# Two expert tables laid side by side: one indirect transfer per step in place of two

## The chip, the cores and the metric

The kernel runs on one core of a Trainium2 chip. The metric is device time in microseconds, the median of several runs of the whole program. The core has TensorE (matmuls), VectorE, ScalarE, GpSimd and SyncE, each with its own instruction stream, and 16 DMA engines that they share.

## The reference, cut to what matters

Three transformer blocks run over 256 tokens of width 1024; the first two also carry, or read, a context of 256 tokens. Each block mixes tokens (attention and other branches) and then applies a layer of experts, 16,384 of them, each one row of a "down" table and one row of an "up" table (1024 float32 numbers each, 4 KB). For every token 8 heads choose 16 experts each, so 128:

```python
def one(args):                       # a block of 128 tokens
    hh, ee, gg = args                # tokens, chosen experts, gates (softmax over 16)
    a = jnp.einsum("tkd,td->tk", peer_down[ee], hh)
    act = (gg * jax.nn.gelu(a)).astype(hh.dtype)
    return jnp.einsum("tk,tkd->td", act, peer_up[ee])
```

Which experts a token takes is known only when its scores have been sorted. Eight blocks of 128 tokens go through this layer in all: four (two of x, two of context) in the first block, two in each of the others, the last with tables of its own and the exact gelu.

## The kernel before, in words

All five engines walk the same list of stages (`Walk.main`); each class (`Vector`, `Tensor`, `Scalar`, `Pool`, `Sync`) issues its own share of each stage, and semaphores tie them. The program is written out flat, so the order on each engine is fixed by the walk.

The expert layer is `gather`. Its tokens lie on the 128 partitions; step s takes one of the 128 choices of a tile of 128 tokens. GpSimd fetches the chosen rows with an indirect DMA, one row per partition, from a column of indices (`fetch`, L3073). In a step s it fetches 128 down rows (0.5 MB) into one of five buffers (ND), and 128 up rows into one of five others (NU), for the step u = s - LAG, eighteen steps earlier. At the end, when only up rows are left, they take turns in the down buffers as well (`down_place`, `up_place`).

VectorE multiplies the down rows with the tokens (in PSUM as HP) and sums along the row in the same instruction: `self.stt(d, d, 1.0, K.HP, M, M, ..., accum=K.AA[...])`, 128x1024. After each group of 16 steps (GK) ScalarE applies gelu to the 16 sums, VectorE multiplies with the 16 gates (GT), and then, step by step, ScalarE writes a diagonal matrix with the weight of each token (`dg`, four buffers). TensorE multiplies that diagonal with the up rows and accumulates in PSUM. In the first of each two tiles it does both halves of 512 columns (`ap`, `av`); in the second it does the first half and VectorE adds the other half (`K.av`, 128x512). A float32 matmul shows as two records in the trace. At the end of a tile `fold` adds the sums, times a row of modulation, to the tokens.

A down buffer is free again when VectorE has read it, an up buffer when TensorE (and, in second tiles, VectorE) has. GpSimd waits for that before it issues the next transfer into it, and it issues in order: down of s, up of u, down of s + 1.

`weave` runs `gather` as the front and another list of stages as the back: after each step it lets the back run as many units as a rate allows (`RATE0` to `RATE2`). In the first gathering (four tiles) these are the queries and top-k choices of the next tiles (`query`, `peer_first`, `peer_pick`), the context's mixing with its attention and gates, and then the x mixing of the second block. In the second and third (two tiles each) they are queries and top-k, and in the second the projection of the third block (`z_block`). The weights for them come over SyncE's queue. A unit stands on each engine between two steps of the gather, so whatever a unit waits for holds the steps behind it on that engine.

A gather can begin when the first indices are known (semaphore `routed`); the gates follow from the same `peer_pick`, a few operations later. The memory for the ten row buffers, the diagonals, the sums (AA) and weights (AW) lies in one arena (`memory`); 8192 bytes per partition are set aside for the descriptors of GpSimd's DMAs.

Of the kernel before, what the change touches and what calls it, by code (L numbers as in the profile page):

```python
# [14 lines left out]
D = 1024  # L15
# [67 lines left out]
ND = NU = 5  # L83
GK = 16
LAG = GK + 2
# [48 lines left out]
class Walk:  # L134
# [3 lines left out]
    def __init__(self, e, K):  # L138
# [9 lines left out]
        self.base, self.shared, self.gathers = 0, 0, 0  # L148
# [338 lines left out]
    def gather(self, tiles, tables, gelu, rows):  # L487
# [6 lines left out]
    def down_place(self, s):  # L494

        x = self.base + LAG // 2 * self.gathers + s
        return self.K.ds[x % ND], (self.S.down_in[x % ND], 16 * (x // ND + 1))

    def up_place(self, u, total):

        i = u - (total - LAG)
        if i < 0 or i % 2 == 0:
            x = self.base - LAG // 2 * self.gathers + (u if i < 0 else total - LAG + i // 2)
            return self.K.us[x % NU], (self.S.up_in[x % NU], 16 * (x // NU + 1))
        return self.down_place(total + i // 2)
# [76 lines left out]
    def main(self):  # L582
# [6 lines left out]
        tables, gelu, gelu2 = (A["peer_down"], A["peer_up"]), ACT.Gelu_apprx_tanh, ACT.Gelu  # L589
# [128 lines left out]
        self.weave(self.gather([0, 1, 2, 3], tables, gelu, [(0, 0, 5), (0, 0, 5), (0, 1, 5), (0, 1, 5)]),  # L718
# [35 lines left out]
        def queries_then_second(queries):  # L754
# [8 lines left out]
            yield ("after", NEXT + LAG - 4)  # L763
            self.second_vectors()
            yield ("after", NEXT + LAG + 2)
# [5 lines left out]
        self.weave(self.gather([0, 1], tables, gelu, [(1, 0, 5), (1, 0, 5)]), queries_then_second(queries), RATE1, done=done)  # L771
# [65 lines left out]
        self.weave(self.gather([0, 1], (A["peer_u_2"], A["peer_v_2"]), gelu2, [(2, 0, 5), (2, 0, 5)]),  # L837
# [48 lines left out]
class Vector(Walk):  # L886
# [414 lines left out]
    def peer_pick(self, l, t, m, ha, hb, meanwhile=None):  # L1301
# [38 lines left out]
        self.tt(gt, gt, m["s8b"][:, hs].unsqueeze(2).to_broadcast([128, n, 16]), M)  # L1340
# [7 lines left out]
    def gather(self, tiles, tables, gelu, rows):  # L1348
# [3 lines left out]
        for s in range(total + LAG):  # L1352
            n, k = divmod(s, NEXT)
            yield (tiles[n], k // 32) if s < total and k % 32 == 0 else None
            if s < total:
                c = base + s
                if k == 0:
                    self.wait_ge(*self.next(S.row_in_psum))
                d, there = self.down_place(s)
                self.wait_ge(*there)  # L1360
                self.stt(d, d, 1.0, K.HP, M, M, inc=self.inc(S.down), free=True, accum=K.AA[n % 2][:, k:k + 1])
            if s >= GK + 1 and (s - 1) % GK == 0 and s - 1 <= total:
                n_, g = divmod((s - 1) // GK - 1, NEXT // GK)
                ks = slice(GK * g, GK * g + GK)
                self.wait_ge(*self.next(S.activated))
                w = K.AW[n_ % 2]
                self.tt(w[:, ks], w[:, ks], K.GT[:, tiles[n_], ks], M, inc=self.inc(S.weighted), free=True)
                self.weighted = self.own()
            u = s - LAG
            if u >= 0:  # L1370
                n, k = divmod(u, NEXT)
                c = base + u
                w = K.AW[n % 2][:, k:k + 1]
                buf, there = self.up_place(u, total)
                if n % 2:
                    self.wait_ge(*there)
                    if k % GK == 0:
                        self.wait_ge(*self.weighted)
                src = buf[:, 512:1024]
                if n % 2 and self.halves(u):  # L1380
                    self.wait_ge(S.up_vector, self.halves(u))
                if n % 2 == 0:
                    pass
                elif k == 0:
                    self.wait_ge(S.tile_done, c // NEXT)
                    self.ts(K.av, src, w, None, M, None, inc=self.inc(S.up_vector), free=True)
                else:
                    self.stt(K.av, src, w, K.av, M, AD, inc=self.inc(S.up_vector), free=True)
# [6 lines left out]
        self.gathers += 1  # L1395

    def fold(self, t, c, n0, gr, g_in):
# [298 lines left out]
class Tensor(Walk):  # L1696
# [438 lines left out]
    def gather(self, tiles, tables, gelu, rows):  # L2135
# [3 lines left out]
        for s in range(total + LAG):  # L2139
# [3 lines left out]
            if u >= 0:  # L2143
# [3 lines left out]
                buf, there = self.up_place(u, total)  # L2147
                self.wait_ge(*there)
                if k == 0 and c:
                    self.wait_ge(S.sum_read, c // NEXT)  # L2150
                ins = self.mm(K.ap, K.dg[c % 4], buf[:, 0:512], k == 0, k == NEXT - 1)
                if n % 2 == 0:
                    ins = self.mm(K.av, K.dg[c % 4], buf[:, 512:1024], k == 0, k == NEXT - 1)
                ins.then_inc(*self.inc(S.up_tensor))
        self.base += total
        self.gathers += 1
# [300 lines left out]
class Scalar(Walk):  # L2457
# [327 lines left out]
    def gather(self, tiles, tables, gelu, rows):  # L2785
# [3 lines left out]
        for s in range(total + LAG):  # L2789
            n, k = divmod(s, NEXT)  # L2790
            yield (tiles[n], k // 32) if s < total and k % 32 == 0 else None
            if s >= GK and s % GK == 0 and s <= total:
                n_, g = divmod(s // GK - 1, NEXT // GK)
                ks = slice(GK * g, GK * g + GK)
                self.wait_ge(S.down, base + s)
# [658 lines left out]
```

## Time and profile before

| what | value |
|---|---|
| median of 3 runs | 4179.11 us (4178.96 to 4184.13) |
| profiled execution, span from first to last instruction | 4362.9 us |
| instructions | 35889 |
| busy: PE, DVE, ACT, POOL | 3358.4, 2577.2, 816.5, 2040.9 us |
| moved by the DMA engines | 1330.31 MB, mean 305 GB/s |
| of these by GpSimd's queue (q0) | 1141.10 MB, 69.3% of 16 engines' span |

The profile takes one execution; its span is longer than the runs that are timed without it. In it PE is TensorE, DVE VectorE, ACT ScalarE, POOL GpSimd and SP SyncE; L906 is line 906 of the kernel, often that of a helper through which many stages issue, so operations are told apart by their tiles and shapes. "Idle before, releaser" is the time for which an engine stood before an instruction, and what ended it; "issue" means that nothing in the profile ended it. Times are in microseconds, durations of single instructions in nanoseconds where the column says so.

### The profile page before, as it was taken

The numbers are of one execution on the slowest core, as the hardware profiler recorded it, in microseconds if no ns is written. First come the engines' busy times: TensorE is split into PE (matmuls) and PEld (weight loads), VectorE is DVE, ScalarE is ACT, GpSimd is POOL, SyncE is SP. The second block draws the span as 40 slices with busy tenths as digits, with TensorE's granted clock in tenths as the row PEclk, the third lists the DMA queues.
The fourth block names the chain that finished last, engine by engine and source line by source line (L and its number), as shares of the span: only waits on it lengthen the run. The fifth ranks groups of instructions, "written<-read, shape, count | busy, mean of one in ns | idle before, by whom it ended". The sixth has DMA issues, their size and how long they took to land.

```text
span 4362.9 us, 35889 instructions
## 1 busy us (share of the span) xinstructions
PE 3358.4 (77%) x11238; PEld 1715.0 (39%) x11238; DVE 2577.2 (59%) x5454; ACT 816.5 (19%) x1926; POOL 2040.9 (47%) x2148
## 2 busy tenths in 40 slices
PE   6889686888767787887687766766878887866766
PEld 2357442356434243551354422221366654422111
DVE  1412768566686846676357674666563347684776
ACT  1311111321211122121211111111231211111111
POOL 0210566655555666666116665566000005676665
PEclk9999899999979899996899988866988998999556
DMA  6663998999999999999849999999400039999999
GB/s 228 227 237 130 338 363 320 375 356 409 401 362 355 343 378 352 392 410 375 298 159 369 333 365 392 372 405 374 157 1 1 1 113 338 352 350 372 379 369 346
DMA packets 380787, 1330.31 MB, mean 305 GB/s; under 512 B 39500, under 2 KB 44876, under 8 KB 377016
## 3 DMA queue, kind: packets, MB, share of 16 engines
q0 software_dynamic: 313344, 1141.10, 69.3%
q1 hardware_dynamic: 61104, 164.18, 10.1%
q10 hardware_dynamic: 6152, 22.74, 1.4%
q8 instruction: 93, 1.52, 0.1%
q14 instruction: 94, 0.77, 0.1%
HBM read 1326.69 MB, written 1.17 MB: 304 GB/s over the span
## 4 chain that ended last, share of the span: by engine, by line
PE 15%; DVE 10%; DMA 9%; issue 7%; POOL 5%; another core or an unknown queue 3%; ACT 2%; ACTq 0%; DVEq 0%; POOLq 0%
PE ps L1701 15%; POOL arena L3075 5%; DMA arena<-in_peer_up,arena 5%; DVE arena L893 3%; DVE arena L906 3%; DMA arena<-in_peer_v,arena 2%; ACT arena L2462 1%; DMA arena<-in_ada_w 1%; DMA arena<-in_peer_u,arena 1%; DMA arena<-in_peer_down,arena 1%; PE ps L1707 1%; DVE arena L914 1%; DVE arena L1287 1%; DVE arena L1282 0%
## 5 line engine op out<-in xcount | busy, mean ns | idle before, releaser
L1701 PE MATMUL ps<-arena 128*128 128x512 f32 (+9 forms) x10500 | 3254.6, 490 | 873.9 <-ACT arena L2462 231.9
L1701 PEld LDWEIGHTS ps<-arena 128*128 128x128 f32 (+4 forms) x10500 | 1621.6, 196 | 2435.2 <-issue 1844.2
L906 DVE SCALAR_TENSOR_TENSOR arena<-arena,ps 128x1024 f32<-128x1024 f32 x1024 | 1240.6, 1217 | 542.1 <-DMA arena<-in_peer_down,arena 289.1
L3075 POOL DMA_INDIRECT arena<-in_peer_down,arena x768 | 747.1, 973 | 654.8 <-DVE arena L910 269.5
L3075 POOL DMA_INDIRECT arena<-in_peer_up,arena x768 | 736.5, 959 | 541.2 <-PE ps L1701 294.3
L2462 ACT ACTIVATE arena<-arena 128x128 f32<-128x128 f32 (+5 forms) x1242 | 444.4, 387 | 1890.8 <-PE ps L1701 636.3
L3075 POOL DMA_INDIRECT arena<-in_peer_u,arena x256 | 248.4, 970 | 647.9 <-DVE arena L910 543.6
L906 DVE SCALAR_TENSOR_TENSOR ps<-arena,ps 128x512 f32<-128x512 f32 x508 | 383.4, 755 | 143.0 <-DMA arena<-in_peer_up,arena 88.8
L2462 ACT ACTIVATE arena<-ps 128x512 f32<-128x512 f32 (+4 forms) x349 | 191.5, 549 | 1165.6 <-PE ps L1701 547.9
L3075 POOL DMA_INDIRECT arena<-in_peer_v,arena x256 | 242.4, 947 | 149.2 <-issue 59.9
L893 DVE TENSOR_TENSOR arena<-arena 128x512 f32<-128x512 f32 (+8 forms) x398 | 246.9, 620 | 72.1 <-ACT arena L2462 42.1
L893 DVE TENSOR_TENSOR arena<-ps,arena 128x512 f32<-128x512 f32 (+3 forms) x192 | 131.3, 684 | 254.8 <-PE ps L1701 220.8
L1707 PE MATMUL ps<-arena 128*128 128x128 f32 (+2 forms) x738 | 129.6, 314 | 124.5 <-DVE arena L893 68.5
L893 DVE TENSOR_TENSOR arena<-arena,ps 128x256 f32<-128x256 f32 (+1 forms) x134 | 73.0, 545 | 222.7 <-PE ps L1701 171.2
L1707 PEld LDWEIGHTS ps<-arena 128*128 128x128 f32 (+2 forms) x738 | 97.8, 157 | 205.8 <-issue 108.6
L2462 ACT ACTIVATE arena<-ps,arena 128x256 f32<-128x256 f32 (+2 forms) x140 | 71.2, 508 | 423.1 <-PE ps L1701 260.4
L910 DVE COPY arena<-ps 128x512 f32<-128x512 f32 (+5 forms) x69 | 39.6, 574 | 172.2 <-PE ps L1701 124.0
L2462 ACT ACT_TABLE_LOAD x81 | 103.9, 1283 | 56.1 <-DVE arena L893 29.8
L1277 DVE MAX8 arena<-ps 128x8 f32<-128x128 f32 x128 | 28.6, 288 | 137.9 <-PE ps L1701 98.7
L3021 POOL DMA_DIRECT2D arena<-in_w_mod x40 | 30.6, 765 | 132.0 <-PE ps L1701 69.6
L906 DVE DVE_READ_ACCUMULATOR arena<-arena,ps 128x1 f32 x1024 | 86.3, 84 | 0.0
L914 DVE TENSOR_REDUCE arena<-ps 128x1 f32<-128x512 f32 (+2 forms) x50 | 30.3, 607 | 81.9 <-PE ps L1701 69.4
(34 smaller groups left out, 565.1 us busy)
## 6 DMA issues: line engine op xcount, KB each, us to landing
arena<-in_w_mod POOLq DMA_DIRECT2D x40, 1024.0 KB, 6.6
arena<-in_gate_blocks SPq DMA_DIRECT2D x16, 2048.0 KB, 7.8
arena<-in_w_in SPq DMA_DIRECT2D x14, 2048.0 KB, 7.9
arena<-in_w_pq SPq DMA_DIRECT2D x13, 2048.0 KB, 16.0
arena<-in_ada_w POOLq DMA_DIRECT2D x24, 1024.0 KB, 8.3
arena<-in_w_out SPq DMA_DIRECT2D x8, 2048.0 KB, 8.0
arena<-in_gate_blocks SPq DMA_DIRECT2D x8, 1792.0 KB
arena<-mod_scratch ACTq DMA_DIRECT2D x26, 512.0 KB
```

The lines of the kernel that those rows point to most:

```text
L893: self.e.tensor_tensor(o, a, b, op).then_inc(*(inc or self.inc(self.S.vec)))
L906: self.e.scalar_tensor_tensor(o, a, s, b, op0, op1, accum_out=accum).then_inc(*(inc or self.inc(self.S.vec)))
L910: self.e.tensor_copy(o, a).then_inc(*(inc or self.inc(self.S.vec)))
L914: self.e.tensor_reduce(o, a, AX, op).then_inc(*(inc or self.inc(self.S.vec)))
L1277: e.max(v[j][:, 0:8], src[j]).then_inc(*self.inc(S.vec))
L1287: e.match_replace(tmp[j], v[j][:, 0:8], src[j], NEG).then_inc(*self.inc(S.vec))
L1701: return self.e.matmul(o, l, r, start=start, stop=stop)
L1707: ins = self.e.transpose(o, x, self.K.ident)
L2462: self.e.activation(o, i, f, bias=bias, scale=scale, accum_out=accum).then_inc(*(inc or self.inc(self.S.act)))
L3021: self.e.dma_start(K.sums[place].rearrange("p (k n) -> p k n", n=512), rows[:, 4 * half:4 * half + 4, :]).then_inc(S.sums_in[place], 16)
L3075: self.e.indirect_dma_start(out=o, out_offset=None, in_=table, in_offset=bass.IndirectOffsetOnAxis(ap=idx.bitcast(U32), axis=0)).then_inc( ...
```

## The change

The host lays each row of the down table and the same row of the up table side by side, so that one row has 2048 numbers (8 KB). A step fetches 128 such rows (1 MB) with one indirect transfer into one of six buffers (NR), and both products read from it: VectorE the first 1024 columns, TensorE (and VectorE in second tiles) the other 1024. LAG falls from 18 to 1: the product with the up row of a step is issued one step after the one with its down row. The groups of 16 go: ScalarE does gelu, gate (an activation that scales by the gate) and diagonal for each step, and waits for the gates (new semaphore `gated`) at the first step for which a new part of them is used. TensorE no longer waits for up rows, since the diagonal tells it that the pair is there. `fold` works in place in the row of modulation, with three operations instead of four. The descriptor space falls to 2048 bytes per partition, the arena grows by 1536 columns. Two stages of the back are held until other steps ("after").

```diff
-ND = NU = 5
+NR = 6
 GK = 16
-LAG = GK + 2
+LAG = 1
...
+    def pair(self, s):
+        x = self.base + s
+        return self.K.pairs[x % NR], (self.S.pair_in[x % NR], 16 * (x // NR + 1))
...
-            yield ("after", 2 * NEXT + LAG + 2)
+            yield ("after", 2 * NEXT + 14)
...
-            yield ("after", NEXT + LAG + 2)
+            yield ("after", NEXT + 16)
... Vector.peer_pick
-        self.tt(gt, gt, m["s8b"][:, hs].unsqueeze(2).to_broadcast([128, n, 16]), M)
+        self.tt(gt, gt, m["s8b"][:, hs].unsqueeze(2).to_broadcast([128, n, 16]), M, inc=self.inc(S.gated))
... Vector.gather
-                d, there = self.down_place(s)
+                buf, there = self.pair(s)
                 self.wait_ge(*there)
+                d = buf[:, 0:1024]
                 self.stt(d, d, 1.0, K.HP, M, M, inc=self.inc(S.down), free=True, accum=K.AA[n % 2][:, k:k + 1])
-            if s >= GK + 1 and (s - 1) % GK == 0 and s - 1 <= total:
...
-                self.tt(w[:, ks], w[:, ks], K.GT[:, tiles[n_], ks], M, inc=self.inc(S.weighted), free=True)
...
                 if n % 2:
+                    w, src = K.AW[n % 2][:, k:k + 1], self.pair(u)[0][:, 1536:2048]
+                    self.wait_ge(S.weighted, c + 1)
... Vector.fold
-        self.tt(K.tpb, K.ap, gr[:, 0:512], M)
-        self.tt(self.X(t)[:, 0:512], self.X(t)[:, 0:512], K.tpb, AD)
-        self.tt(K.tpb, K.av, gr[:, 512:1024], M, inc=self.inc(S.sum_read))
-        self.tt(self.X(t)[:, 512:1024], self.X(t)[:, 512:1024], K.tpb, AD, inc=self.inc(S.tile_done))
+        self.tt(gr[:, 0:512], K.ap, gr[:, 0:512], M)
+        self.tt(gr[:, 512:1024], K.av, gr[:, 512:1024], M, inc=self.inc(S.sum_read))
+        self.tt(self.X(t), self.X(t), gr, AD, inc=self.inc(S.tile_done))
... Tensor.gather
                 self.wait_ge(S.diagonal, c + 1)
-                buf, there = self.up_place(u, total)
-                self.wait_ge(*there)
+                buf = self.pair(u)[0]
...
-                ins = self.mm(K.ap, K.dg[c % 4], buf[:, 0:512], k == 0, k == NEXT - 1)
+                ins = self.mm(K.ap, K.dg[c % 4], buf[:, 1024:1536], k == 0, k == NEXT - 1)
... Scalar.gather
-            if s >= GK and s % GK == 0 and s <= total:
...
-                self.wait_ge(S.down, base + s)
-                self.act(K.AW[n_ % 2][:, ks], K.AA[n_ % 2][:, ks], gelu, inc=self.inc(S.activated))
...
+                if k in K.routed_at[tiles[n]]:
+                    self.wait_ge(*self.next(S.gated))
+                self.wait_ge(S.down, c + 1)
+                self.act(w, K.AA[n % 2][:, k:k + 1], gelu, inc=self.inc(S.activated), free=True)
+                self.act(w, w, ACT.Copy, scale=K.GT[:, tiles[n], k:k + 1], inc=self.inc(S.weighted))
                 if c >= 4:
                     self.wait_ge(S.up_tensor, c - 3)
-                self.act(K.dg[c % 4], K.ident, ACT.Copy, scale=K.AW[n % 2][:, k:k + 1], inc=self.inc(S.diagonal), free=True)
+                self.act(K.dg[c % 4], K.ident, ACT.Copy, scale=w, inc=self.inc(S.diagonal))
... Pool.gather
-                if s >= ND:
-                    self.wait_ge(S.down, c - ND + 1)
...
-                self.fetch(o, down, K.EI[:, tiles[n], k:k + 1], there[0])
...
-                self.fetch(o, up, K.EI[:, tiles[n], k:k + 1], there[0])
+                self.freed(max(0, s - NR + 1))
+                o, there = self.pair(s)
+                self.fetch(o, table, K.EI[:, tiles[n], k:k + 1], there[0])
... memory, layout, kernel
-    K.ds, K.us = [gm(D) for _ in range(ND - 1)] + [more(D)], [gm(D) for _ in range(NU - 1)] + [more(D)]
+    K.pairs = [gm(2 * D) for _ in range(NR - 1)] + [arena[:, NB:NB + 2 * D]]
...
+    f["peer_rows"] = np.concatenate([np.asarray(inputs["peer_down"]), np.asarray(inputs["peer_up"])], 2).reshape(2 * 16384, 2 * D)
+    f["peer_rows_2"] = np.concatenate([np.asarray(inputs["peer_u_2"]), np.asarray(inputs["peer_v_2"])], 2).reshape(16384, 2 * D)
...
-    nc = bacc.Bacc("TRN2", target_bir_lowering=False, num_devices=1, dynamic_dma_scratch_size=8192)
+    nc = bacc.Bacc("TRN2", target_bir_lowering=False, num_devices=1, dynamic_dma_scratch_size=2048)
```

`freed(n)` waits until TensorE and, in second tiles, VectorE have read the pairs of the first n steps.

## Rows read from the trace of the kernel before

**Rows 1.** the page: busy time of each engine, DMA share in 40 slices.

```profile
PE 3358.4 (77%) x11238; PEld 1715.0 (39%) x11238; DVE 2577.2 (59%) x5454; ACT 816.5 (19%) x1926; POOL 2040.9 (47%) x2148
...
DMA  6663998999999999999849999999400039999999
```

**Rows 2.** windows: us, then PE PEld DVE ACT POOL busy, clock, DMA share, GB/s.

```profile
447.00:950.00 503.00, 387.66 (x1315) 208.05 (x1315) 328.53 (x819) 102.30 (x260) 304.62 (x314) 0.92 0.94 350
950.00:1150.00 200.00, 174.34 (x570) 107.92 (x570) 132.95 (x224) 36.27 (x90) 110.84 (x118) 0.97 1.02 408
1150.00:1750.00 600.00, 459.08 (x1163) 216.51 (x1161) 418.95 (x999) 120.23 (x305) 376.63 (x385) 0.88 0.96 362
1750.00:1950.00 200.00, 169.95 (x588) 110.19 (x588) 133.33 (x226) 41.58 (x103) 120.39 (x128) 0.95 1.01 400
1950.00:2073.00 123.00, 89.21 (x102) 23.26 (x102) 81.40 (x125) 21.13 (x54) 76.13 (x82) 0.61 0.98 377
2269.00:2570.00 301.00, 230.52 (x799) 121.83 (x800) 216.38 (x602) 47.67 (x115) 193.82 (x197) 0.91 0.95 349
2570.00:2970.00 400.00, 270.83 (x448) 93.09 (x446) 234.29 (x371) 59.82 (x155) 239.56 (x250) 0.78 0.99 389
2970.00:3066.00 96.00, 68.14 (x81) 17.75 (x82) 63.98 (x98) 15.46 (x42) 61.31 (x66) 0.64 0.98 371
3605.00:3900.00 295.00, 224.88 (x796) 121.52 (x796) 213.46 (x597) 47.72 (x115) 190.88 (x196) 0.92 0.95 352
3900.00:4354.00 454.00, 315.10 (x416) 88.12 (x416) 294.17 (x457) 69.37 (x181) 299.89 (x317) 0.68 0.98 371
```

**Rows 3.** waits of GpSimd over the span: us in total, times, longest us.

```profile
POOL arena L3075 <- issue: 508.0, 1534, 2.9
POOL arena L3075 <- PE ps L1701: 349.7, 230, 10.5
POOL arena L3075 <- DVE arena L906: 193.0, 178, 8.1
```

**Rows 4.** GpSimd's gathers, from the page's groups: busy, mean ns, idle before.

```profile
L3075 POOL DMA_INDIRECT arena<-in_peer_down,arena x768 | 747.1, 973 | 654.8 <-DVE arena L910 269.5
```

**Rows 5.** timeline, last tile: start us, us, engine, operation, idle before.

```profile
4101.25 0.94 POOL L3075 DMA_INDIRECT arena<-in_peer_v,arena  x1 [0.30 <-issue]
4101.80 1.22 DVE L906 SCALAR_TENSOR_TENSOR arena<-arena,ps 128x1024 f32<-128x1024 f32 x1 [0.53 <-DMA arena<-in_peer_u,arena]
4102.49 0.94 POOL L3075 DMA_INDIRECT arena<-in_peer_u,arena  x1 [0.30 <-issue]
4102.94 0.08 DVE L906 DVE_READ_ACCUMULATOR arena<-arena,ps 128x1 f32 x1
4103.06 0.51 ACT L2462 ACTIVATE arena<-arena 128x16 f32<-128x16 f32 x2 [6.64 <-issue]
...
4103.19 2.05 PE L1701 MATMUL ps<-arena 128*128 128x512 f32 x2 [0.53 <-issue]
```

**Rows 6.** DMA issues: times issued, KB each, median us from issue to landing.

```profile
arena<-in_w_mod POOLq DMA_DIRECT2D x40, 1024.0 KB, 6.6
```

**Rows 7.** ScalarE's groups by shape in the first gathering, columns as in rows 4.

```profile
L2462 ACT ACTIVATE arena<-arena 128x128 f32<-128x128 f32 x516 | 185.4, 394 | 454.4 <-PE ps L1701 215.1 <-DVE arena L893 97.7 <-issue 84.6
L2462 ACT ACT_TABLE_LOAD x44 | 56.5, 1283 | 12.0 <-PE ps L1701 8.6
L2462 ACT ACTIVATE arena<-ps,arena 128x256 f32<-128x256 f32 x64 | 30.4, 475 | 292.4 <-PE ps L1701 166.0 <-issue 65.0 <-remote 59.3
...
L2462 ACT ACTIVATE arena<-arena 128x1 f32<-128x1 f32 x23 | 4.7, 203 | 13.2 <-DVE arena L901 12.2 <-issue 0.3
```

**Rows 8.** timeline: blocks of queries and of projections; columns as in rows 5.

```profile
3576.61 7.41 PE L1701 MATMUL ps<-arena 128*128 128x128 f32 x64 [0.94 <-ACT arena L2462]
...
2724.78 15.77 PE L1701 MATMUL ps<-arena 128*128 128x512 f32 x31 [0.78 <-ACT arena L2462]
...
2734.85 0.94 POOL L3075 DMA_INDIRECT arena<-in_peer_up,arena  x1 [10.52 <-PE ps L1701]
```

More of the change, by code:

```diff
@@ L147, in __init__ @@
         self.rows, self.units = 0, 0
-        self.base, self.shared, self.gathers = 0, 0, 0
+        self.base, self.shared = 0, 0
         self.halves_in = 0
@@ L485, in peer_topk, with gather @@
         yield from self.peer_pick(l, t, m, 0, 8)
-    def gather(self, tiles, tables, gelu, rows):
+    def gather(self, tiles, table, gelu, rows):
         total = NEXT * len(tiles)
@@ L588, in main @@
         zpair = lambda who: K.H2[:, 2 * who:2 * who + 2, 0:928]
-        tables, gelu, gelu2 = (A["peer_down"], A["peer_up"]), ACT.Gelu_apprx_tanh, ACT.Gelu
+        table, gelu, gelu2 = A["peer_rows"], ACT.Gelu_apprx_tanh, ACT.Gelu
         def temps(mem):
@@ L717, in main @@
         done = self.until(queries, (0, 0))
-        self.weave(self.gather([0, 1, 2, 3], tables, gelu, [(0, 0, 5), (0, 0, 5), (0, 1, 5), (0, 1, 5)]),
+        self.weave(self.gather([0, 1, 2, 3], table, gelu, [(0, 0, 5), (0, 0, 5), (0, 1, 5), (0, 1, 5)]),
                    ctx_then_x(queries), RATE0, done=done)
@@ L762, in queries_then_second @@
             self.second_asked()
-            yield ("after", NEXT + LAG - 4)
+            yield ("after", NEXT + 14)
             self.second_vectors()
-            yield ("after", NEXT + LAG + 2)
+            yield ("after", NEXT + 16)
             self.folded(5)
@@ L769, in queries_then_second @@
                 yield from self.z_block(0, j)
-        self.weave(self.gather([0, 1], tables, gelu, [(1, 0, 5), (1, 0, 5)]), queries_then_second(queries), RATE1, done=done)
+        self.weave(self.gather([0, 1], table, gelu, [(1, 0, 5), (1, 0, 5)]), queries_then_second(queries), RATE1, done=done)
         self.folded(6)
@@ L1346, in peer_topk, with gather @@
         yield from self.peer_pick(l, t, m, 0, 8)
-    def gather(self, tiles, tables, gelu, rows):
+    def gather(self, tiles, table, gelu, rows):
         K, S = self.K, self.S
@@ L1372, in gather @@
                 c = base + u
-                w = K.AW[n % 2][:, k:k + 1]
-                buf, there = self.up_place(u, total)
                 if n % 2:
-                    self.wait_ge(*there)
[L1377 to L1388, printed above, removed]
+                    w, src = K.AW[n % 2][:, k:k + 1], self.pair(u)[0][:, 1536:2048]
+                    self.wait_ge(S.weighted, c + 1)
+                    if self.halves(u):
+                        self.wait_ge(S.up_vector, self.halves(u))
+                    if k == 0:
+                        self.wait_ge(S.tile_done, c // NEXT)
+                        self.ts(K.av, src, w, None, M, None, inc=self.inc(S.up_vector), free=True)
+                    else:
+                        self.stt(K.av, src, w, K.av, M, AD, inc=self.inc(S.up_vector), free=True)
                 if k == NEXT - GK:
@@ L2133, in peer_topk, with gather @@
         yield from self.peer_pick(l, t, m, 0, 8)
-    def gather(self, tiles, tables, gelu, rows):
+    def gather(self, tiles, table, gelu, rows):
         K, S = self.K, self.S
@@ L2783, in peer_topk, with gather @@
         yield from self.peer_pick(l, t, m, 0, 8)
-    def gather(self, tiles, tables, gelu, rows):
+    def gather(self, tiles, table, gelu, rows):
         K, S = self.K, self.S
@@ L3028, in modhalf, with gather @@
         yield from self.units_of(2)
-    def gather(self, tiles, tables, gelu, rows):
+    def gather(self, tiles, table, gelu, rows):
         K, S = self.K, self.S
         base, total = self.base, NEXT * len(tiles)
-        down, up = tables
         for s in range(total + LAG):
@@ L3261, in memory @@
     K.sums = [K.wbuf[2][:, 0:2048], K.wbuf[2][:, 2048:4096], arena[:, NB:NB + 2048]]
-    gm = Mem(arena, (GR, K.BG))
-    more = Mem(arena, (NB, NB + 2 * D))
-    K.ds, K.us = [gm(D) for _ in range(ND - 1)] + [more(D)], [gm(D) for _ in range(NU - 1)] + [more(D)]
-    K.dg, K.AA, K.AW = [gm(128) for _ in range(4)], [gm(128) for _ in range(2)], [gm(128) for _ in range(2)]
-    K.tpb = gm(512)
+    gm = Mem(arena, (G0, K.BG))
+    K.pairs = [gm(2 * D) for _ in range(NR - 1)] + [arena[:, NB:NB + 2 * D]]
+    K.dg = [gm(128) for _ in range(4)]
+    more = Mem(arena, (NB + 2 * D, NB + 2 * D + 1536))
+    K.EI, K.GT = more(4, 128, dt=I32), more(4, 128)
+    K.AA, K.AW = [more(128) for _ in range(2)], [more(128) for _ in range(2)]
     K.HP, K.ap, K.av = K.psum[:, 0:1024], K.psum[:, 1024:1536], K.psum[:, 1536:2048]
```

79 lines of the change are left out of this document (16 added, 63 removed).

## The prediction

> **What bounds the kernel now.** I read the busy line per slice first [rows 1]: the DMA digit is 8 or 9 outside the start and the two breaks between the gathers, and no compute engine is busy over 77% of the span. The three stretches of gathering (447 to 2073 us, 2269 to 3066, 3605 to 4354) are 3,172 of the span's 4,362.9 us, so the time per gather step decides. Cutting them into ten [rows 2] shows three kinds. Where weights stream beside the gather (950 to 1150, 1750 to 1950, 2570 to 2970) the queues move 389 to 408 GB/s at a DMA share of 0.99 to 1.02. Where the gather is alone with few other tasks (1950 to 2073, 2970 to 3066, 3900 to 4354: 673 us) they move 371 to 377 at 0.98. Where queries and top-k run beside it (the other four, 1,699 us) they move 349 to 362, mean 355, at 0.94 to 0.96. So DMA is the bound, but the gather alone doesn't reach what the same engines carry with a second queue beside it.
>
> The waits of GpSimd say why [rows 3]: of 2,048 gathers issued, 1,534 followed the one before with only "issue" ahead of them, 0.33 us on average, so their buffer was already free. One issue is busy for 0.97 us in the first of four such groups [rows 4]; with 0.30 us between issues it repeats every 1.24 us in the undisturbed rows [rows 5], 2.48 us for the two of a step, while a step takes 3,172 / 1,024 = 3.10 us. After each wait GpSimd catches up at 0.52 MB in 1.24 us, 423 GB/s, hardly above what the engines drain. The backlog stays thin, and any wait becomes a hole.
>
> **The change part by part.** *One transfer instead of two.* 1,024 of 2,048 issues go. The bytes stay 1,024 x 1.05 MB. I take the issue of an 8 KB row at the 0.97 us of a 4 KB row, since it still names 128 rows; if it cost as much as two, 1.9 us would still fit a 3 us step. GpSimd then feeds 1.05 MB in 1.24 us, twice the drain, and refills after a wait. What is late next is the DMA engines, or the buffers.
> The gain is bounded by [rows 2]: at best all lone stretches reach 400 GB/s (the row of 1750 to 1950, the middle of the three with weights); at worst none gains. In the 673 quiet us I take the upper end, 673 x (1 - 372/400) = 47 us, because there only the feed is short. In the 1,699 us with top-k the upper end is 1,699 x (1 - 355/400) = 191 us; there other engines also hold buffers, so I take a quarter of the gap, to 366 GB/s: 1,699 x (1 - 355/366) = 51 us. Stretches with weights: 0. Whether a byte goes faster in 8 KB pieces than in 4 KB ones no row tells: fewer pieces could gain up to the ends above, longer ones lose as much again; I take 0.
>
> *Six buffers, and one chain.* Before, a down buffer was held until VectorE had read it, an up buffer until TensorE had, eighteen steps apart. Now a pair is held through both. One round: issue to landing, 6.6 us (median of 1 MB transfers issued by GpSimd [rows 6]); VectorE 1.22 + 0.08 [rows 5]; ScalarE's gelu and gate on 128x1 at 0.20 each and the diagonal 0.39 [rows 7], with some 0.3 for the two waits on its own results (an estimate, from the 0.51 us in which two small ScalarE operations pass in [rows 5], and bounded by 0 and 0.6); TensorE 2.05 in the quiet row [rows 5]; GpSimd's 0.30. Sum 11.3 us. Six buffers at 2.62 us a step (1.05 MB at 400 GB/s) cover 15.7, at 3.0 us a step 18. So 4.4 to 6.7 us of disturbance is hidden, and nothing is lost in quiet stretches. Because a pair is freed by TensorE, a long task on VectorE, ScalarE or TensorE now delays the same buffer; that is the slower rival.
>
> *Row by row on ScalarE.* Per step 0.20 + 0.20 more [rows 7], against the 64 group activations that go: about 400 us more ScalarE work, on an engine busy 19% of the span [rows 1]; VectorE loses 64 small multiplications. No group of 16 waits for three engines in turn any more. Hidden behind the DMA; the cost if that cover is gone is 0.4 us a step, 410 us.
> Waits added: ScalarE waits at every step for VectorE's sum. Queued behind it are evictions for queries, projections and attention, whose banks TensorE wants, and at a table's first rows it also waits for the gate. GpSimd's wait is for TensorE and VectorE alone; queued behind it is only the next pair. In the first gathering each background exp or sigmoid (64 of 128x256 [rows 7]) now stands between two gelus. A load of 1.28 us takes place where the function changes (44 there now). Bounds: 0, or 64 x 2 x 1.28 = 164 us if each lay on the path. It exceeds the 4.4 us only together with another block; I take a fifth, 30 us.
> A rule of the Trainium skill speaks against this edit: its page "ScalarE: Activation LUTs" (section "Table sets: the hidden batching unit") asks for activations to be batched by set. The same page (section "What ACT_TABLE_LOAD costs") puts a switch at 2.66 us with its drain, where the row has 1.28 us for the load alone. By the page's figure the 30 us would be 62.
>
> *Ends and folds.* The last pair of each of three gathers now passes VectorE and ScalarE before TensorE, 1.30 + 1.1 = 2.4 us, three times: 7 us. The fold is one operation shorter, on VectorE, beside DMA: 0. Head: weights load beside it already: 0. The smaller descriptor scratch and moved tables and buffers: 0, since at most six pairs are in flight; if the scratch were short, GpSimd would wait at an issue, which is below.
>
> Sum: -47 - 51 + 30 + 7 = -61 us on the profiled 4,362.9 us, 4,302. The span shown is all that I have of the profiled execution; it is 184 us (4.4%) above the median 4,179.11 of the runs, so profiling stretches it and I scale by 0.958: -58 us, 4,121 us.
>
> **The rivals.** *The chain holds the pairs (slower).* Place: TensorE blocks of queries and projections. One query block is 64 matmuls in 7.41 us, and a long block of 15.77 us already made GpSimd wait 10.52 us [rows 8]. A block beyond 4.4 us idles the DMA for the rest, 3.0 us for a query block. Counting from the code 21 query blocks and some 20 others of that size in the three gathers, 41 x 3.0 = 123 us; with 30 us for tables, 7 for the ends and the quiet 47 gained, +113 us, scaled +108: 4,287 us; without that gain, 4,332. It decides where the blocks come faster than six steps. For: TensorE is 76 to 77% busy beside top-k [rows 2], and the spare steps between the two halves are gone. Against: at 3 us a step the cover is 6.7 us, which leaves 0.7 us of a query block, and the old up buffers had the same GpSimd wait.
> *The feed is all the gain (much faster).* All lone stretches reach 400 GB/s: 47 + 191 - 7 = 231, scaled 221: 3,958 us. For: 1,534 unblocked issues. Against: the waits on TensorE (230, 349.7 us) and VectorE (178, 193.0 us) [rows 3], which no feed removes.
> *The engines carry no more (no change).* If 371 to 377 GB/s is what one queue can draw, the issue saved is hidden anyway: 4,179 us, within 8. For: a share of 0.98. Against: 1.02 with weights.
> *Tables on the path (slower).* Every background activation pays both loads in the chain: 164 + 7 - 47 = +124, scaled +119: 4,298 us. It decides where exp and sigmoid come at each step of a loaded stretch. Against: ScalarE's share of 19%. The Trainium skill's page "ScalarE: Activation LUTs" (section "Table sets: the hidden batching unit") would have it so.
>
> **How the numbers follow.** Forecast 0.45 (its own range 4,065 to 4,165, from a top-k gain between nothing and half the gap); feed 0.13; no change 0.12; chain 0.23; tables 0.07. Faster by over 0.2% (8 us, about what a measurement can tell): 0.45 + 0.13 and 0.01 of the no-change case, 0.59. Within 0.2%: 0.11. Slower: 0.30. The range goes from 3,965, which leaves out half of the feed case and no more, to 4,255, which takes in the milder half of chain and tables: 0.07 below, 0.13 above.
>
> **What would show it.** Right: GpSimd's "issue" rows fall to about 1,024 or fewer with real waits, its busy time halves to about 1,000 us, the quiet stretches rise to 395 GB/s or more, the stretches with top-k to about 366, table loads in the first gathering rise above 44 without ScalarE standing in the chain. Wrong: GpSimd waiting on TensorE for much more than 350 us, a DMA share below 0.9 beside queries (chain), ScalarE's loads ahead of late diagonals (tables), or an unchanged 372 GB/s in the last 400 us (engines).

## The result, and the profile after

The kernel after takes 4263.99 us (median of 4 runs, 4255.73 to 4269.81) against 4179.03 us of the one before (4 runs, 4172.66 to 4184.13): ratio 1.0197, with a 95% interval of 1.0178 to 1.0217. It is 85 us slower; 58 us faster was forecast, and 4255 us was the upper end of the range.

The profiled execution of the kernel before, 4362.9 us, on which the prediction rests, was a disturbed one. A second profile, of the same program with a smaller descriptor space (first experiment), spans 4184.1 us and is the kernel before in what follows. Outside the gathers the two agree within 10 us; from first to last issue the three gathers take 3,151.5 us in the one and 2,963.6 us in the other. All of the excess lay where the prediction read its rates.

The page of the kernel after, its busy line and DMA share in 40 slices (against [rows 1]):

```profile
PE 3329.3 (78%) x11238; PEld 1688.0 (40%) x11238; DVE 2539.0 (60%) x5382; ACT 1491.4 (35%) x4025; POOL 1047.9 (25%) x1124
...
DMA  6663899789999989999868999899600026999998
```

ScalarE does 675 us more than in [rows 1], GpSimd half as much. A dip has appeared in the first gathering, the 7 in the eighth slice.

To compare like with like, the next two fences cut the gathers by steps, not by time (columns as in [rows 2]; bounds from the starts of VectorE's 128x1024 sums). First the kernel before, second profile: steps 32 to 96 (queries), 96 to 144 (the context's attention), 144 to 224 (its gates), 416 to 480 (gates of the second block), 544 to 736 (second gather, queries and top-k), 960 to 1023 (the lone end):

```profile
524.00:717.00 193.00, 158.40 (x520) 77.03 (x518) 152.01 (x448) 31.52 (x80) 133.52 (x132) 0.98 1.01 388
717.00:857.00 140.00, 120.38 (x354) 58.80 (x355) 78.91 (x166) 45.59 (x122) 86.68 (x93) 0.91 0.95 363
857.00:1133.00 276.00, 236.67 (x775) 148.00 (x774) 184.80 (x313) 55.80 (x135) 157.02 (x164) 0.94 1.00 395
...
1692.00:1886.00 194.00, 166.78 (x575) 108.54 (x574) 134.72 (x223) 42.07 (x101) 119.91 (x128) 0.94 1.02 411
...
2263.00:2845.00 582.00, 426.94 (x980) 170.35 (x979) 383.38 (x816) 93.76 (x239) 374.55 (x386) 0.85 1.00 390
...
3988.00:4151.00 163.00, 124.17 (x127) 30.47 (x126) 124.97 (x194) 24.75 (x66) 117.25 (x125) 0.54 1.03 409
```

The same steps in the kernel after:

```profile
547.00:738.00 191.00, 157.04 (x509) 75.49 (x507) 152.09 (x443) 63.40 (x205) 65.35 (x67) 0.97 0.99 390
738.00:912.00 174.00, 129.32 (x338) 59.47 (x338) 91.24 (x182) 112.92 (x248) 44.03 (x47) 0.84 0.79 293
912.00:1192.00 280.00, 231.90 (x763) 144.87 (x762) 180.31 (x306) 150.52 (x330) 78.12 (x82) 0.95 0.98 392
...
1764.00:1978.00 214.00, 169.58 (x575) 112.49 (x575) 127.87 (x217) 128.47 (x265) 59.02 (x63) 0.94 0.93 366
...
2356.00:2944.00 588.00, 421.37 (x955) 164.81 (x955) 388.11 (x821) 192.24 (x612) 186.43 (x193) 0.85 0.97 387
...
4083.00:4244.00 161.00, 116.77 (x128) 28.09 (x127) 119.85 (x190) 56.61 (x189) 56.22 (x60) 0.63 0.99 406
```

Two things are to be seen. The lone gather moves 406 GB/s after and 409 before, and beside queries 390 and 387 stand against 388 and 390: the gain that the prediction looked for in [rows 2] isn't there, because the kernel before already runs at these rates (63 lone steps take 163 us before and 161 after: 1.6% in place of the 7% that was taken). And the loss has places: 34 us at the attention, 20 us at the second gates, where the DMA share falls to 0.79 and 0.93 and ScalarE is busy 113 of 174 and 128 of 214 us. These two are 54 of the 70 us between the two spans. From first to last issue the first gathering takes 1,602 us in place of 1,534, the second 754 in place of 752, the third 674 in place of 678: the loss lies in the first. (The beginnings and ends are left out of the fences. With LAG 1 the up rows no longer trail by 18 steps, so the first 32 steps of each gather take 21 to 22 us more, and what follows its last sum, up to the next gather or the end, 23 to 28 us less.)

GpSimd in the kernel after, its waits (against [rows 3]):

```profile
POOL arena L3025 <- PE ps L1678: 1578.5, 757, 20.8
...
POOL arena L3025 <- DVE ps L898: 358.3, 179, 10.9
...
POOL arena L3025 <- issue: 95.6, 81, 6.0
```

It now nearly always waits for a pair to be read, by TensorE or VectorE. That alone is no loss: an issue that is twice as fast as the DMA is bound to run into full buffers. The page's group of the gathers and the issue of one (against [rows 4, 6]):

```profile
L3025 POOL DMA_INDIRECT arena<-in_peer_rows,arena x1024 | 981.3, 958 | 2867.5 <-PE ps L1678 1578.5
...
arena<-in_peer_rows,arena POOLq DMA_INDIRECT x1024, 9.6
```

An issue of 8 KB rows costs 958 ns, as one of 4 KB rows did; from issue to landing 9.6 us pass in the median. In the lone end it is 9.8 us here and 5.6 us in the kernel with LAG 3 (below), where fewer pairs are under way; so some 4 us of it go by behind earlier pairs. One step in the lone end (timeline, against [rows 5]):

```profile
4140.29 2.07 PE L1678 MATMUL ps<-arena 128*128 128x512 f32 x2 [0.41 <-ACT arena L2437]
4140.44 1.22 DVE L898 SCALAR_TENSOR_TENSOR arena<-arena,ps 128x1024 f32<-128x1024 f32 x1 [0.59 <-DMA arena<-in_peer_rows,arena]
...
4141.71 1.02 ACT L2437 ACTIVATE arena<-arena 128x1 f32<-128x1 f32 x3 [1.47 <-DVE arena L898]
...
4142.78 1.12 PE L1678 MATMUL ps<-arena 128*128 128x512 f32 x2 [0.42 <-ACT arena L2437]
```

Sum, three ScalarE operations in 1.02 us, product: a step of 2.5 us, with the DMA the last to come (VectorE waits 0.59 us for it). ScalarE in the first gathering, by shape (against [rows 7]):

```profile
L2437 ACT ACTIVATE arena<-arena 128x1 f32<-128x1 f32 x1045 | 256.8, 246 | 518.0 <-DVE arena L898 498.4
L2437 ACT ACTIVATE arena<-arena 128x128 f32<-128x128 f32 x515 | 206.4, 401 | 53.3 <-PE ps L1678 4.6 <-ACT arena L2437 2.2
L2437 ACT ACT_TABLE_LOAD x159 | 204.0, 1283 | 20.5 <-PE ps L1678 6.7 <-DVE arena L898 5.7
L2437 ACT ACTIVATE arena<-ps,arena 128x256 f32<-128x256 f32 x64 | 30.3, 473 | 116.5 <-PE ps L1678 115.7
```

159 table loads where there were 44, some 148 us more, beside some 252 us for the rows' 1,022 further operations on 128x1. In the whole program there are 196 loads against 81. What they look like beside the attention (timeline, ScalarE and TensorE's product in the same stretch; lines of other engines are left out):

```profile
784.52 1.02 ACT L2437 ACTIVATE arena<-arena 128x1 f32<-128x1 f32 x3 [2.71 <-DVE arena L898]
...
785.62 1.28 ACT L2437 ACT_TABLE_LOAD   x1
...
786.91 0.47 ACT L2437 ACTIVATE arena<-ps,arena 128x256 f32<-128x256 f32 x1
...
787.28 0.19 ACT L2437 ACTIVATION_READ_ACCUMULATOR arena<-ps,arena 128x1 f32 x1
787.49 1.28 ACT L2437 ACT_TABLE_LOAD   x1
...
788.79 1.02 ACT L2437 ACTIVATE arena<-arena 128x1 f32<-128x1 f32 x3
...
789.86 3.34 PE L1678 MATMUL ps<-arena 128*128 128x512 f32 x4 [1.64 <-ACT arena L2437]
789.89 1.28 ACT L2437 ACT_TABLE_LOAD   x1
...
793.06 1.02 ACT L2437 ACTIVATE arena<-arena 128x1 f32<-128x1 f32 x3
```

One row's three operations, a load, the exp, a load back to gelu, the next row: 4.27 us from row to row (784.52, 788.79, 793.06) without a gap on ScalarE, where a step of this stretch took 140 / 48 = 2.9 us before. TensorE waits for the diagonal, GpSimd for TensorE, and the DMA share falls. So in these rows ScalarE, busy 35% of the whole span, sets the pace.

### The profile page after: what moved, and what is told of

It is laid out like the page before. It is cut to its first block, busy times and chain, and to the rows that moved or that the text cites. A ratio compares the mean times of both kernels' runs of the same rounds, so it can differ in the third digit from the quotient of the medians.

```text
span 4253.9 us, 36782 instructions
## 1 busy us (share of the span) xinstructions
PE 3329.3 (78%) x11238; PEld 1688.0 (40%) x11238; DVE 2539.0 (60%) x5382; ACT 1491.4 (35%) x4025; POOL 1047.9 (25%) x1124
## 4 chain that ended last, share of the span: by engine, by line
PE 18%; DMA 17%; DVE 11%; issue 3%; ACT 2%; POOL 0%; ACTq 0%; DVEq 0%; POOLq 0%
PE ps L1678 17%; DMA arena<-in_peer_rows,arena 16%; DVE arena L885 4%; DVE arena L898 3%; ACT arena L2437 2%; DMA arena<-in_ada_w 1%; DVE ps L898 1%; DVE arena L906 1%; PE ps L1684 1%; DVE arena L1274 0%; DVE arena L1279 0%; DVE arena L1290 0%; DVE arena L1269 0%; DVE arena L1284 0%; ACT L2437 0%
## 5 line engine op out<-in xcount | busy, mean ns | idle before, releaser
L1678 PE MATMUL ps<-arena 128*128 128x512 f32 (+8 forms) x10500 | 3228.4, 487 | 803.4 <-ACT arena L2437 690.0
L1678 PEld LDWEIGHTS ps<-arena 128*128 128x128 f32 (+4 forms) x10500 | 1595.8, 194 | 2356.2 <-ACT arena L2437 1409.9
L3025 POOL DMA_INDIRECT arena<-in_peer_rows,arena x1024 | 981.3, 958 | 2867.5 <-PE ps L1678 1578.5
L2437 ACT ACTIVATE arena<-arena 128x1 f32<-128x1 f32 (+2 forms) x3226 | 966.5, 303 | 1600.6 <-DVE arena L898 1253.1
L885 DVE TENSOR_TENSOR arena<-arena 128x512 f32<-128x512 f32 (+8 forms) x326 | 234.4, 719 | 27.7 <-PE ps L1678 8.2
L906 DVE TENSOR_REDUCE arena<-arena 128x32 f32<-128x512 f32 (+7 forms) x64 | 54.6, 853 | 17.1 <-ACT arena L2437 15.1
L1290 DVE FIND_INDEX8 arena<-arena 128x8 uint32<-128x128 f32 (+1 forms) x192 | 60.1, 332 | 0.0
L1284 DVE MAX8 arena<-arena 128x8 f32<-128x128 f32 (+1 forms) x192 | 50.8, 328 | 0.0
```

The source lines that it names most:

```text
L885: self.e.tensor_tensor(o, a, b, op).then_inc(*(inc or self.inc(self.S.vec)))
L906: self.e.tensor_reduce(o, a, AX, op).then_inc(*(inc or self.inc(self.S.vec)))
L1284: e.max(v[j][:, 8:16], tmp[j]).then_inc(*self.inc(S.vec))
L1290: e.max_index(ix[j][:, 8:16], v[j][:, 8:16], tmp[j]).then_inc(*(self.drain(b) if last else self.inc(S.vec)))
L1678: return self.e.matmul(o, l, r, start=start, stop=stop)
L2437: self.e.activation(o, i, f, bias=bias, scale=scale, accum_out=accum).then_inc(*(inc or self.inc(self.S.act)))
```

## The experiments

Theories: *tables* (the loads between rows cost the time), *depth* (six pairs don't cover the chain), *lock step* (one step between the two products ties the engines to each other), and *profile* (the feed gain was an artefact of one execution). Times are medians; each ratio is to the kernel before on the same chip, with its 95% interval. Steps are numbered through the three gathers. The intervals are some 0.2% to either side, so a difference of two such times under some 10 us isn't clear of noise; windows of the same steps in two traces help there.

**The kernel before with less descriptor space.**

```diff
-dynamic_dma_scratch_size=8192
+dynamic_dma_scratch_size=2048
```

> The kernel before, with 2048 in place of 8192 bytes of descriptor space and nothing else. It also gives a second profile of the kernel before. If the descriptor space costs nothing (as predicted): 4179 us within 8, ratio 1.000. If five and five transfers in flight need more of it: GpSimd waits at an issue, 4200 us or more. On the profile: if profiling stretches this program, its profiled span is again some 4363 us, 184 above its timed runs; if the profiled execution of before was a single disturbed one, the span is near 4179 us, and the lone-gather rows of it then show 400 GB/s or more in place of 371 to 377.

4180.57 us, ratio 1.0004 (0.9994 to 1.0015); profiled span 4184.1 us. The smaller space costs nothing, and two profiles of what is otherwise one program are 179 us apart. That the space of 8192 bytes stretched the first is unlikely: "Before, row by row" below has it too, and its profiled span, 4210.7 us, is no longer than its timed runs (4215.55). GpSimd's waits in the second profile:

```profile
POOL arena L3075 <- issue: 423.8, 1386, 0.5
POOL arena L3075 <- PE ps L1701: 350.3, 341, 11.0
POOL arena L3075 <- DVE arena L906: 182.8, 210, 8.4
```

1,386 issues with only "issue" ahead stand here beside a DMA share of 0.95 to 1.03 in the stretches shown, 1.00 or more in all but the attention. So such rows don't say that the issue holds the DMA up: 2.48 us of GpSimd per step lie just under the 2.59 us that the DMA needs (163 us for 63 lone steps).

**After, with two transfers per pair.**

```diff
-self.fetch(o, table, K.EI[...], there[0])
+for j in range(2):
+    self.fetch(o[:, D * j:D * j + D], table[j], K.EI[...], there[0])
```

> The kernel after, but each pair filled by two transfers of 4 KB rows from the two old tables (2,048 issues again), both to one semaphore; buffers, lag and row-by-row chain stay. If GpSimd's issue rate was the limit (the prediction's first step): slower than after by about 98 us, 4362 us. If the feed term is only an artefact of the profiled execution: within 15 us of after, 4250 to 4280 us timed, while its profiled span is some 180 us longer than its timed runs. If 8 KB rows are dearer for the engines than 4 KB rows: faster than after, near 4179 us.

4310.54 us, ratio 1.0322 (1.0302 to 1.0342): 47 us over the kernel after, between the two forecasts. Its profiled span, 4305.6 us, is no longer than its timed runs, so profiling as such stretches nothing: the first execution was an exception. The wide transfer is worth something under the one chain, and not only where a stall has to be caught up. In the lone end of this kernel, where nothing disturbs, 63 steps take 165 us (161 in the kernel after), and GpSimd hardly waits for a buffer (window of that end, and its waits in it):

```profile
4130.00:4295.00 165.00, 117.33 (x127) 29.32 (x128) 119.57 (x189) 56.79 (x190) 112.84 (x120) 0.63 1.00 398
...
POOL arena L3026 <- issue: 40.1, 117, 0.6
POOL arena L3026 <- DVE ps L898: 4.0, 3, 2.1
```

So here GpSimd's own issue sets the pace, as the prediction had it, but it costs 0.07 us a step. Where the rest of the 47 us arises isn't shown.

**After, without gelu (no table for the rows).**

```diff
-self.act(w, K.AA[n % 2][:, k:k + 1], gelu, ...)
+self.act(w, K.AA[n % 2][:, k:k + 1], ACT.Copy, ...)
```

> The kernel after, with gelu left out in the gathers: a plain copy by the same instruction in its place, so that ScalarE needs no table for the rows (table loads fall from 196 to some 40 or 80). If table loads in the chain are the loss: 85 us or more faster than after, 4180 us or less. If the chain's waits on background work of TensorE and VectorE are the loss: 10 to 35 us faster, 4230 to 4255 us. If ScalarE has slack for them: 4264 us within 8.

4185.28 us, ratio 1.0016 (1.0005 to 1.0027); 28 loads. 79 of the 85 us are gone. They are those of 168 loads: the kernel after has 196, the one before 81, so 115 of them come with the change. Most return where they were lost (windows of the same steps as above, attention and second gates, 30 and 24 us):

```profile
736.00:880.00 144.00, 116.86 (x338) 55.13 (x338) 91.04 (x182) 66.57 (x213) 43.89 (x47) 0.93 0.89 349
...
1716.00:1906.00 190.00, 164.03 (x574) 107.63 (x574) 131.16 (x218) 67.36 (x218) 59.70 (x63) 0.96 1.01 416
```

**After, with LAG 2, and with LAG 3.** `LAG = 1` becomes 2 or 3.

> The kernel after, with the product of the up row two steps behind the down row's in place of one (LAG 2), still six pairs. If the loss is lock step (TensorE standing for ScalarE's diagonal, with background work behind it): 30 to 85 us faster than after, 4180 to 4235 us, and TensorE's wait for ScalarE falls well below 690 us. If the loss is too few pairs: each pair is held one step longer, so slower than after by 20 us or more, 4285 us or above, with GpSimd's wait on TensorE above 1,579 us. If tables are the loss: 4264 us within 10.

4215.79 us, ratio 1.0085 (1.0068 to 1.0102): 48 us back, and 157 and 196 us at the two places (174 and 214 in the kernel after). TensorE's wait for ScalarE falls from 690 to 630 us.

> The kernel after with LAG 3. LAG 2 took 48 us off. If lock step still costs: another 10 to 30 us faster, 4185 to 4205 us. If the pairs run out instead (three of six held between the two products): slower than LAG 2, 4230 us or more, and GpSimd's waits on TensorE grow again.

4418.17 us, ratio 1.0567 (1.0546 to 1.0587): 154 us worse than LAG 1. The lone end shows why (window of steps 960 to 1023 of this kernel, and its issues in it, as in [rows 6]):

```profile
4227.00:4405.00 178.00, 122.78 (x126) 30.23 (x126) 119.51 (x189) 56.60 (x189) 57.17 (x61) 0.55 0.97 369
...
arena<-in_peer_rows,arena POOLq DMA_INDIRECT x61, 5.6
```

178 / 63 = 2.83 us a step; six pairs go round in 17.0 us, of which two further steps are 5.7. That leaves 11.3 us for the round with LAG 1, if nothing but the pairs holds this stretch.

**After, without gelu and with LAG 2.** Both edits.

> The kernel after, with gelu left out in the gathers (a copy in its place) and LAG 2. Leaving gelu out alone gave 4185 us, LAG 2 alone 4216, the kernel after 4264. If table loads and lock step are two separate losses, they add: 4264 - 79 - 48 = 4137 us, faster than the kernel before. If LAG 2 only hides the stalls that the loads make (one loss seen twice): 4175 to 4190 us, and what is left is the DMA bound that the kernel before had too.

4193.02 us, ratio 1.0035 (1.0022 to 1.0049). The gains don't add (4137 us), and the time lies 3 us above the forecast for one loss seen twice: without loads LAG 2 is worth nothing (8 us worse). So what it gave back were stalls that the loads made. That lock step costs nothing by itself isn't shown, since LAG 2 also holds each pair a step longer, which can offset a gain.

**After, with five pairs.** `NR = 6` becomes 5.

> The kernel after with five pairs in place of six. If the depth is at its edge (a chain of 11.3 us or more against 5 x 2.56 = 12.8 us): 40 us or more slower than after, above 4300 us, and a sixth pair was worth as much. If depth has reserve, as the prediction's cover of 4.4 us or more would have it (2 us left with five): within 15 us of after, 4250 to 4280 us.

4348.46 us, ratio 1.0415 (1.039 to 1.044). The sixth pair is worth 84 us, though in the lone end five move 406 GB/s as well (163 us for 63 steps). So depth has no reserve for disturbances. A seventh pair wasn't tried.

**Before, row by row.** Groups of one, LAG kept at 18; each up product of VectorE waits for its own row's weight.

```diff
-GK = 16
-LAG = GK + 2
+GK = 1
+LAG = 18
...
-                self.weighted = self.own()
+                weighted[s - 2] = self.own()
```

> The kernel before (two transfers, ten buffers, LAG 18) with groups of one row in place of 16: gelu and gate at each step, so as many table loads as in the kernel after (some 196), but with 18 steps between the down and the up product. If a table load costs only because the pair is held while it lasts: 4179 to 4195 us, since here no buffer waits for it. If the loads cost because they hold ScalarE's background work and what waits for that: 4240 us or more, like the kernel after. VectorE also multiplies 1,024 gates of 128x1 one by one, some 0.1 us each, and waits for ScalarE at each step: up to 20 us of either result.

4215.55 us, ratio 1.0097 (1.008 to 1.0115), between the forecasts: 196 loads cost 38 us at most where 18 steps and separate buffers lie between the two products, and 17 of these at the attention (157 us against 140). Slack halves the loss; it doesn't remove it.

**Two transfers and no gelu.** The edits of the second and the third experiment.

> The kernel after with two transfers of 4 KB rows per pair and gelu left out (a copy in its place): six pairs, one chain, no table loads, nothing gained by the wide rows. Two transfers alone cost 46 us over the kernel after (4311 against 4264), leaving gelu out alone gave 79. If these are separate terms: 4185 + 46 = 4231 us, and then the one chain with six pairs costs 4231 - 4178 = 53 us, the wide transfer gives 46 back, and the loads are what is left of the loss. If the wide transfer only helps the buffers to refill after stalls that the loads make: 4185 to 4200 us.

4239.14 us, ratio 1.0145 (1.0123 to 1.0168). The terms are separate, within 8 us: the one chain with six pairs, without loads and without wide rows, costs 59 us; wide rows give 54 back (4239 to 4185; 47 with gelu); the loads take 79 (71 with two transfers). The 59 us aren't at one place: from first to last issue the three gathers take 25, 17 and 8 us more than before, and by steps (the first 32 of each gather aside) the largest parts are 18 us in 544 to 736 and 9 us in 800 to 960.

**Gelu left out beside the attention only, or beside the first gates only.**

```diff
-gelu
+ACT.Copy if 104 <= c < 140 else gelu
```

and the same with `144 <= c < 212`.

> The kernel after with gelu left out (a copy in its place) in 36 of 1,024 steps only, 104 to 139 of the first gather, where the context's attention takes its 16 exp activations. About 32 of the 168 additional table loads go. If what counts is where a load stands (the attention goes from TensorE over ScalarE and VectorE back to TensorE, and the gather's products wait behind it): some 34 of the 79 us come back, 4230 us. If each load costs alike: 32/168 of 79, 15 us, 4249 us.

> The kernel after with gelu left out (a copy in its place) in steps 144 to 211 of the first gather only, where 24 sigmoid activations of the context's gates stand between the rows; about 48 of the 168 additional loads go. If what counts is where a load stands (here weights stream beside the gather, the queues move 402 GB/s in the kernel after as in the one before, and nothing comes back to TensorE by way of a sigmoid at once): 3 us or less, 4261 us. If each load costs alike: 48/168 of 79, 23 us, 4241 us.

4238.18 us (ratio 1.015, 1.0124 to 1.0175) with 30 loads fewer, and 4256.95 us (1.0191, 1.0169 to 1.0213) with 46 fewer. So 26 and 7 us. The 7 us are within the noise, but the traces bear both out: the attention takes 150 us where it took 174, and steps 144 to 224 take 273 where they took 279. The attention's window in the first of the two:

```profile
739.00:889.00 150.00, 116.70 (x336) 55.19 (x336) 91.09 (x180) 73.80 (x216) 43.84 (x46) 0.92 0.87 338
```

That is 0.9 us a load at the attention and 0.15 at the first gates (0.5 at the second, from the kernel without gelu): the place counts, not the number. Both fell between the two forecasts, nearer to that of the place.

**After, gelu by tanh.** The whole computation, in 188 steps with tanh and three further operations on ScalarE; VectorE halves the sum.

```diff
+                if BY_TANH(c):
+                    self.act(w, a, ACT.Square, scale=0.42291843, ...)
+                    self.act(w, w, ACT.Identity, scale=a, bias=a)
+                    self.act(w, w, ACT.Tanh, scale=1.5957691216)
+                    self.act(w, w, ACT.Identity, scale=a, bias=a)
```

> The kernel after, and the whole computation: in steps 96 to 211 and 408 to 479 of the first gather gelu is written as y + y tanh(1.596 (y + 0.179 y^3)) with y half the sum (VectorE halves it), four ScalarE operations in place of one. If tanh comes in the same tables as exp and sigmoid, most of the 168 additional loads go. If loads are the loss whatever the activation: 60 to 79 us faster than after, less some 3 x 0.3 us of chain in 188 steps where it isn't hidden (0 to 170 us, most likely under 20): 4190 to 4215 us. If it was gelu itself, or if length of the chain costs as much as the loads: 4255 us or more.

4249.54 us, ratio 1.0174 (1.015 to 1.0198); 71 loads in place of 196. A miss: only 14 us came back, 12 of them at the second gates (202 us against 214) and none at the attention, which still takes 174 us. The two fences show ScalarE there by shape, first the kernel after, then this one with the window of the stretch:

```profile
L2437 ACT ACT_TABLE_LOAD x38 | 48.8, 1283 | 1.8
L2437 ACT ACTIVATE arena<-arena 128x1 f32<-128x1 f32 x100 | 24.5, 245 | 39.1 <-DVE arena L898 37.2
```

```profile
L2438 ACT ACTIVATE arena<-arena 128x1 f32<-128x1 f32 x240 | 70.0, 292 | 46.0 <-DVE arena L899 39.7
...
L2438 ACT ACT_TABLE_LOAD x5 | 6.4, 1283 | 0.3
...
738.00:912.00 174.00, 122.67 (x336) 55.78 (x336) 91.48 (x182) 114.77 (x354) 44.46 (x47) 0.90 0.81 294
```

42 us of loads went and 45 us of row operations came: the same ScalarE time, the same stretch. At the attention a load costs what any ScalarE work between the rows costs. TensorE's granted clock doesn't set the length of the stretch either: it was 0.91 there before and 0.84 in the kernel after, and here it is 0.90 while the stretch is as long as at 0.84. At the second gates the same exchange left ScalarE as busy (125 us against 128) and yet gave 12 us back, which this doesn't explain; it stays open. That tanh needs no load of its own beside exp and sigmoid agrees with the Trainium skill, page "ScalarE: Activation LUTs", section "Table sets: the hidden batching unit", which lists it in both sets.

No kernel beat the one before. The best with pairs that computes all is LAG 2, 0.85% slower; the one without gelu only draws level.

## Why the prediction was wrong

*The feed, -47 and -51: the step that failed first.* It compared 371 to 377 GB/s of the lone gather [rows 2] with 400 and called the difference GpSimd's. In the undisturbed profile these stretches run at 409, and those with queries at 388 to 390; of the 7% that the lone gather was to gain 1.6% were there. That is nearest to the rival "the engines carry no more", though its 371 to 377 GB/s aren't what they carry. The count of "issue" rows [rows 3] misled too: it stays at 1,386 with the DMA full. GpSimd's halved work came true (1,048 us), and so did most of the signs of being right (81 "issue" rows, 406 GB/s lone, 387 beside queries); set against a disturbed profile, they couldn't tell a gain from none. The wide transfer is worth 47 to 54 us, but against two transfers under the same chain, not against the kernel before.

*The scaling.* Seeing a span 184 us above the median, I multiplied the sum by 0.958. A factor would be right if everything were stretched; the 188 us lay in the gathers alone, in the very rates from which the gain was read.

*Six buffers, one chain: the round about right, the cover too small.* The 11.3 us per round are what LAG 3 gives back, and quiet stretches lose nothing. In part the sum is luck: issue to landing, 6.6 us in it, is 5.6 where few pairs are under way, so its other terms must be 1 us short. But the 4.4 to 6.7 us beyond the round don't hide the disturbances: 59 us without loads (two transfers), 84 more with one pair less. The rival that had this put it at blocks of queries on TensorE, 41 of 3.0 us, 123 us. With two transfers and no loads the largest part does lie there (18 us in 544 to 736), but the kernel after loses 6 us in these 192 steps and none in steps 32 to 96, so the size was wrong. Where those 59 us arise, engine by engine, isn't shown; only that they are spread.

*Tables, +30: the term that was mis-sized.* Without gelu 71 to 79 us come back, for 168 loads; at 79/168, 0.47 us each, the 115 that the change adds would be some 54 us (an estimate). The two ends, 0 and 164, held it; taking a fifth was the error. The fifth rested on the cover: a pair of loads exceeds 4.4 us only together with another block, as if each came alone. At the attention, where 16 exp come between steps 108 and 134, they don't: in the rows shown a row of the gather with its exp and two loads takes 4.27 us where a step took 2.9, one after the other, and each uses up 1.4 us of the cover. ScalarE's 19% of the span [rows 1], the argument against the rival, is a mean over stretches: here it is busy 65% and has no gap in the steps shown. The condition of the rival "tables on the path" (exp and sigmoid at each step of a loaded stretch) was met there. Its price of 1.28 us a load was too high everywhere: 0.9 us at the attention, 0.15 at the first gates. The Trainium skill's page "ScalarE: Activation LUTs" (section "What ACT_TABLE_LOAD costs") puts a switch at 2.66 us with its drain; here the load starts 0.08 us after the row's last operation (785.54 to 785.62) and the exp 0.01 us after the load, so the 1.28 us of the row are the switch.

*The small terms.* Descriptor space 0: right. No loss from fold or moved tables shows: the second and third gathers end level (lone steps 80 against 81 us and 161 against 163). The +7 at the ends isn't seen by itself; the shorter lag moves 20 us and more from the end of each gather to its beginning.

By way of two runs the change is +59 us for one chain, -54 for wide rows and +79 for loads. That this makes 84 of the 85 us follows from the path; what the runs add is that the last two depend little on their order (within 8 us). The kernel that has the 59 us has 28 loads, the one before 81; no run shows what those 53 cost there, and the one chain costs more than 59 us by that much.

## What to carry to other kernels

When a profile's span is off the timed median, find the stretch that holds the excess before you read a rate or a gain from it, and don't correct by a factor. An engine that issues without waiting isn't the limit if what it feeds is full; ask for the share downstream. Before work moves onto an engine that looks idle over the span, look at that engine in the stretch where its other work comes thickest: here 48 steps of 1,024 made 34 of the 70 us between the two profiles.

## What was not expected of the hardware

Two executions under the profiler, of one program but for its descriptor space, differed by 4.3%, all of it in gathers (lone rate 371 against 409 GB/s), while its timed runs lay between 4168.9 and 4190.2 us; what held the DMA up in that one isn't known. Rows of 8 KB and of 4 KB move at nearly the same rate when nothing disturbs (406 and 409 GB/s; 161 and 163 us for 63 steps), and a GpSimd issue costs the same for both (958 and 973 ns), so the bytes per issue double at no cost.
